# Attention scores from high and low parts of the turned queries and keys, in place of a native float32 product

**Profiler page.** The page is one execution under the profiler, slowest core; times in us unless marked ns, Lnnn a source line. Parts: engine busy times, 40 slices in busy tenths (PEclk is TensorE's granted clock), DMA queues, the critical chain, the costliest instruction groups (busy, mean ns, idle before and its releaser), DMA issues.

```text
span 948.2 us, 12500 instructions
## 1 busy us (share of the span) xinstructions
PE 928.1 (98%) x5068; PEld 800.5 (84%) x5068; DVE 724.2 (76%) x971; ACT 576.6 (61%) x730; POOL 1.4 (0%) x9
## 2 busy tenths in 40 slices
PE   4999999999999999999999999999999999999996
PEld 3898888988888888888889889888888888888885
DVE  5887898787867867767867688888878676866755
ACT  4578889764356644555345889887435564545540
POOL 0000000000000000000000000000000000000000
PEclk9999999999999999999999999999999999999998
DMA  9546444584485655566453544456756656555621
GB/s 330 159 160 200 135 156 156 185 303 166 156 266 183 200 195 178 194 201 207 157 162 122 204 159 157 132 179 192 261 177 216 229 185 203 189 179 196 202 90 45
DMA packets 118457, 174.62 MB, mean 184 GB/s; under 512 B 3968, under 2 KB 78976, under 8 KB 117888
## 3 DMA queue, kind: packets, MB, share of 16 engines
q1 hardware_dynamic: 118256, 173.79, 55.1%
q10 hardware_dynamic: 144, 0.03, 0.0%
HBM read 172.76 MB, written 1.05 MB: 183 GB/s over the span
## 4 chain that ended last, share of the span: by engine, by line
PE 97%; DVE 1%; DMA 1%; ACT 0%; SPq 0%; issue 0%; DVEq 0%
PE ring L541 16%; PE ring L543 16%; PE ring L542 16%; PE ring L594 9%; PE ring L590 9%; PE ring L593 5%; PE ring L591 5%; PE misc L543 5%; PE misc L541 5%; PE misc L542 4%; PE misc L771 2%; PE misc L809 1%; PE misc L829 1%; PE ring L714 1%; DMA sb_hb<-in_w_in_dram 1%; PE ring L725 1%
## 5 line engine op out<-in xcount | busy, mean ns | idle before, releaser
L1245 DVE TENSOR_TENSOR sb_w_lo<-sb_raw,sb_w_hi 128x2048 fp32r<-128x2048 f32 x138 | 294.7, 2148 | 67.5 <-ACT sb_w_hi L925 67.4
L925 ACT CAST sb_w_hi<-sb_raw 128x2048 fp32r<-128x2048 f32 x138 | 246.2, 1795 | 16.1 <-DMA sb_raw<-in_w_proj_rnn_dram 3.9
L541 PE MATMUL ring<-sb_w_hi,sb_x_both 128*128 128x512 f32 x272 | 108.1, 397 | 0.0
L594 PE MATMUL ring<-sb_x_both,sb_w_hi 128*128 128x512 f32 x272 | 107.6, 396 | 0.0
L590 PE MATMUL ring<-sb_x_both,sb_w_hi 128*128 128x512 f32 x272 | 107.5, 395 | 0.0
L543 PE MATMUL ring<-sb_w_hi,sb_x_both 128*128 128x512 f32 x272 | 106.1, 390 | 0.0
L542 PE MATMUL ring<-sb_w_lo,sb_x_both 128*128 128x512 f32 x272 | 106.0, 390 | 0.0
L593 PE MATMUL ring<-sb_x_both,sb_w_lo 128*128 128x256 f32 x272 | 75.7, 278 | 0.0
L591 PE MATMUL ring<-sb_x_both,sb_w_lo 128*128 128x256 f32 x272 | 75.4, 277 | 0.0
L541 PE MATMUL ring<-sb_x_both,sb_w_hi 128*128 128x256 f32 x256 | 73.0, 285 | 0.0
L543 PE MATMUL ring<-sb_x_both,sb_w_lo 128*128 128x256 f32 x256 | 72.4, 283 | 0.0
(11 more groups left out here) (223 smaller groups left out, 2085.8 us busy)
## 6 DMA issues: line engine op xcount, KB each, us to landing
sb_raw<-in_w_in_dram SPq DMA_DIRECT2D x40, 1024.0 KB, 5.2
sb_raw<-in_w_up_dram SPq DMA_DIRECT2D x34, 1024.0 KB, 5.2
sb_raw<-in_w_down_dram SPq DMA_DIRECT2D x18, 1024.0 KB, 4.9
sb_raw<-in_w_proj_attn_dram SPq DMA_DIRECT2D x8, 1024.0 KB, 5.0
sb_raw<-in_w_proj_rnn_dram SPq DMA_DIRECT2D x8, 1024.0 KB, 5.1
sb_hb<-in_w_up_dram SPq DMA_DIRECT2D x8, 1024.0 KB, 5.2
sb_raw<-in_w_out_dram SPq DMA_DIRECT2D x6, 1024.0 KB, 6.0
sb_raw<-in_w_ple_gate_dram SPq DMA_DIRECT2D x6, 1024.0 KB, 5.7
```

The lines of the kernel that those rows point to most:

```text
L541: nc.tensor.matmul(dst, lhs[0], rhs[0], start=first, stop=False)
L594: last = nc.tensor.matmul(bank_of(*key), hi[:, cols], x_both[:, k + 1], start=False, stop=k + 2 == KT)
L925: nc.scalar.copy(hi_at[home][:, at], raw_at[home][:, at]).then_inc(s_hi_part, 1)
L1245: nc.vector.tensor_tensor(lo_at[home][:, 0:size], raw_at[home][:, 0:size], hi_at[home][:, 0:size].bitcast(F32), ALU.subtract).then_inc(s_s ...
```

**Starting point.**

| quantity | before |
|---|---|
| measured time, median of 3 | 950.86 us |
| span of the profiled execution | 948.2 us |
| TensorE (PE) busy | 928.1 us, 98% |
| VectorE (DVE) busy | 724.2 us, 76% |
| ScalarE (ACT) busy | 576.6 us, 61% |
| share of TensorE in the chain that ended last | 97% |
| score products (L809) in that chain | 1% |
| TensorE busy, 85 to 165 us (attention stage of the first layer) | all of it |
| VectorE busy, 85 to 95 / 95 to 105 us | 8.77 / 8.80 of 10 us |
| granted TensorE clock, 20 to 900 us | 1.00 |

**Task.**

```python
def layer(h, i):
    z = h @ w_in[i]
    q, k, v, xr, yr, ga, gr = jnp.split(z, split_points, axis=-1)
    q = partial_rope(q.reshape(bsz, s, N_HEADS, HEAD_DIM), cos, sin)
    k = partial_rope(k.reshape(bsz, s, N_KV_HEADS, HEAD_DIM), cos, sin)
    attn = local_attention(q, k, v, attn_sink[i])
    ...

def local_attention(q, k, v, sink):
    ...
    logits = jnp.einsum('bnqhgd,bnkhd->bnhgqk', qb, kb,
                        preferred_element_type=jnp.float32) * (HEAD_DIM ** -0.5)
    logits = jnp.where(valid[None, :, None, None], logits, -1e30)
    ...
    probs = jax.nn.softmax(jnp.concatenate([logits, sink_col], axis=-1), axis=-1)[..., :-1]
    out = jnp.einsum('bnhgqk,bnkhd->bnqhgd', probs.astype(v.dtype), vb)
```

**Change tried.** The copies of the turned heads now round to fp32r (qkT is the high part). VectorE subtracts them from the misc banks and writes the low parts of the queries to a_lo and of the keys to rows of a_hi, two buffers that are otherwise unused at that point: four pairs behind the gate inputs of block ga0, the fifth behind the convolution there. Each score product becomes three fp32r products of the same size. What waited for the copies by ScalarE now waits for the low parts by VectorE.

```diff
-        qkT = sb("qkT", [P, QK_HEADS, SEQ])
+        qkT = sb("qkT", [P, QK_HEADS, SEQ], F32R)
...
+        def qk_lo_of(pair):
+            first = 2 * pair
+            if first < HEADS:
+                return a_lo[:, first:first + 2, :]
+            return a_hi[:, 0:HEADS, :].rearrange("p (g i) s -> p g i s", g=KV_HEADS)[:, :, 0, :]
...
                     if i == 4:
-                        pe.wait_ge(s_qk_ready, value("qk_ready", l, 4))
+                        pe.wait_ge(s_qk_lo_ready, value("qk_lo_ready", l, 4))
...
                 if r == 0:
-                    pe.wait_ge(s_qk_ready, value("qk_ready", l, 4))
+                    pe.wait_ge(s_qk_lo_ready, value("qk_lo_ready", l, 4))
                 else:
                     if r == TT:
-                        pe.wait_ge(s_qk_ready, value("qk_ready", l, 5))
+                        pe.wait_ge(s_qk_lo_ready, value("qk_lo_ready", l, 5))
                     pe.wait_ge(s_exp_done, value("exp_done", l, 5 * r))
+                keys = [qkT[:, HEADS + g, :], a_hi[:, GROUP * g, :]]
                 for i in range(GROUP):
-                    last = nc.tensor.matmul(misc[:, i // 2, SEQ * (i % 2):SEQ * (i % 2 + 1)],
-                                            qkT[:, GROUP * g + i, b * P:(b + 1) * P], qkT[:, HEADS + g, :],
-                                            start=True, stop=True)
+                    head = GROUP * g + i
+                    last = three(misc[:, i // 2, SEQ * (i % 2):SEQ * (i % 2 + 1)],
+                                 [x[:, head, b * P:(b + 1) * P] for x in (qkT, a_lo)], keys, True, True)
...
-                    pe.wait_ge(s_qk_ready, value("qk_ready", l, 5))
+                    pe.wait_ge(s_qk_lo_ready, value("qk_lo_ready", l, 5))
...
+            def qk_lo(l, steps):
+
+                for i in steps:
+                    dve.wait_ge(s_qk_ready, value("qk_ready", l, i + 1))
+                    pair = QK_PAIRS[i]
+                    nc.vector.tensor_tensor(qk_lo_of(pair), misc[:, min(i, 3), :].rearrange("p (h s) -> p h s", h=2),
+                                            qkT[:, 2 * pair:2 * pair + 2, :].bitcast(F32),
+                                            ALU.subtract).then_inc(s_qk_lo_ready, 1)
...
                     gate_input(l, i)
+                    if name == "ga0":
+                        qk_lo(l, range(4))
                     split_to(l, name, 1)
                     if i + 2 < 2 * RNN_BLOCKS:
                         conv(l, i + 2)
+                    if name == "ga0":
+                        qk_lo(l, [4])
                     if 2 <= i <= 5:
                         softmax_max(l, i - 2)
```

More of the change, by code:

```diff
@@ L238 @@
 PER = dict(
-    ln_step=2 * TT * LN_STEPS, ln_norm=4 * TT, x_turned=3 * 4, x_hi=3 * 4, x_ready=3 * 4,
+    qk_lo_ready=5, ln_step=2 * TT * LN_STEPS, ln_norm=4 * TT, x_turned=3 * 4, x_hi=3 * 4, x_ready=3 * 4,
     rope_step=6, qk_turned=5, qk_ready=5,
@@ L347, in hybrid_encoder @@
         s_qk_ready = sem("qk_ready")
+        s_qk_lo_ready = sem("qk_lo_ready")
         s_scores = sem("scores")
```

**Outcome.** New time over old: 1.0104, so slower.

The changed kernel takes 960.11 us (median of 4 runs, 959.86 to 961.03) against 950.83 us before: slower by 9.3 us, ratio 1.0104 with a 95% interval of 1.0089 to 1.0118. The forecast was 959.5 us.

What follows compares the result with a forecast made beforehand. The prediction took TensorE to bound the kernel: 950.86 + 8.2 (wait) - 2.3 (shorter products) = 956.8 us, and 1 to 2 us a layer for a lower clock made 959.5 us, range 955.5 to 964.0.

Steps and rivals of the forecast that it cites:

- The wait: Turn of the fifth pair: TensorE stands still 4.1 us for four subtractions behind the gate input, 8.2 us over both layers.
- The saving: Score rounds: twelve fp32r products take 1.44 us against 1.73 us, saving 0.3 us a round, 2.3 us over eight.
- The clock: Products behind the 4 us stall: the clock may fall to its lower level, costing an estimated 1 to 2 us a layer.
- VectorE's own work: VectorE's own 3.3 us a layer are covered by the delay, as TensorE is then later than VectorE.
- The strongest way to the other side: VectorE reaches the four subtractions early, its wait for ScalarE resolving differently: no stall, 948.6 us; chance 0.03 for faster.

**Why the prediction was right.**

The prediction was that the shorter score products save about 2.3 us, that TensorE loses 8.2 us waiting for VectorE, that a lower clock adds 1 to 2 us a layer, and that the kernel takes 959.5 us. It takes 960.11 us, 9.3 us more than before.

**The main cause** is the place of four subtractions in VectorE's order. They stood behind the gate inputs of a block, and TensorE, which is busy through the whole stage, had to have them to turn the next pair of heads into a PSUM bank. It stood idle for 3.96 us in each of the two layers, and its clock fell from 2.4 to 1.2 GHz behind that. With these subtractions moved ahead of the split of the gate weights and the gate inputs in VectorE's order, to a place where what they read was already there, and nothing else changed, the kernel took 949.01 us in place of 960.11 us.

**The wait: right, in place and size.** The prediction put the end of the gate input at 95.50 us and four subtractions of 2.6 us behind it, against a turn that TensorE wanted at 93.97 us, and so 4.1 us. The four took 2.4 us. Between the turns of the first four pairs and of the fifth the changed kernel needs 4.14 us more in the first layer and 4.12 us more in the second. A kernel with the wait and the subtractions but the old native products took 963.07 us, so the loss needs no new product.

**The saving: right.** The prediction read 0.12 us for a product of 256 columns from a projection that used the same kind of product, and 0.3 us saved a round. At full clock the rounds did save 0.29 us each, and a kernel with three such products for each score and no low parts took 947.86 us against 950.67 us, of which 2.3 us lie behind the first turned tiles by the traces. In the changed kernel six of the eight rounds bring it; the first round of each layer, right behind the wait, runs at half clock, its products 0.21 us apart, about 2.5 us for a round that took 1.73 us before.

**The clock: right that it falls; its size was a guess that came out.** The prediction took the fall from the end of the kernel before, where it said that the granted clock was 0.68 in the first two microseconds behind the last products. That was misread. The last product ends at 940.42 us, and the window ahead of the one that was quoted still shows full clock (length, busy (instructions), clock, DMA share, GB/s):

```profile
940.00:942.00 2.00, 0.42 (x4) 1.00 0.00 0
```

By narrower windows the clock is 1.00 until 942.5 us and falls before 943 us, over 2 us behind the last product. Read so, the row still allows a fall behind a wait of 4 us, and the fall came. Measured, the same instructions took 17.30 us behind the 4 us wait and 15.74 us behind a wait of 1.5 us, at which the clock stayed at 1.00: 1.56 us a layer. The prediction put 1 to 2 us a layer on it, and 2.7 us for both layers into its sum, without a row for the size; that this is close to the measured 3.1 us is partly luck, as in the kernel with the same wait and the old native products the low clock cost 1.7 us in one layer and 2.9 us in the other. The Trainium skill ("TensorE: Matmul & The Clock Gate", "HAM oscillation — how this bites in real kernels") describes this: long idle gaps between groups of products throttle the clock again, and each gap pays for it anew. The trace agrees, with the clock at 0.50 behind each of the two waits.

**VectorE's own work: covered, as forecast, in the changed kernel, but not free in itself.** The prediction held that the five subtractions of a layer (3.3 us by its count; VectorE was busy 5.9 us longer in both layers, so 3.0 us each) cost nothing beyond the wait, and TensorE has no other new wait there. Once the long wait was removed by moving the first four subtractions ahead, a small one appeared: 0.4 us a layer for a PSUM bank that ScalarE empties, with VectorE and ScalarE 0.6 us late. The prediction did not see this second path.

**The strongest way to the other side** was that VectorE would reach the subtractions early, for 948.6 us. It did not in the order as written, since VectorE's wait for ScalarE within the gate inputs was there in both layers (1.14 and 1.15 us before, 1.15 us in both after). With the order changed, that time very nearly came out: 949.01 us.

The sum for a layer is +4.14 us of wait, +1.56 us of low clock and four rounds of 0.29 us saved, which makes 4.5 us, and 9.1 us for two layers. The medians differ by 9.3 us, and the profiled executions by 9.1 us from the first turned tiles to the end.

**What to carry to other kernels.**

A cheaper product on the busiest engine is worth only what remains after the new step on another engine has been given its place: find in the trace when the busy engine wants the result, and put the step so that its end comes before that, best ahead of a wait that the other engine has anyway. A wait of the busy engine can cost more than its length: one of 4 us cost 5.7 us here through the clock, one of 1.5 us cost no more than itself.

**What was not expected of the hardware.**

The low clock did not last equally long behind equal waits. Behind a wait of 3.96 to 3.98 us with native score products it cost 1.7 us in one layer (clock at 0.50 from about 98.7 to 102.1 us) and 2.9 us in the other (about 566.4 to 573.2 us, of which TensorE worked from 567.23 us on), while the changed kernel lost 1.56 us in both. Nor did the fall always come at the same point: in the changed kernel it came about 0.2 and 0.6 us after TensorE had taken up work again, and in the second layer of the kernel with native products about 0.9 us before. What decides this was not found.

The first 20 us did not always take equally long either, with the change or without it. The times of the kernel before lie between 950.03 and 951.29 us, 12 of 25 below 950.4 us and 12 above 950.7 us, and the kernels with the products alone and with the subtractions moved ahead spread as widely (947.66 to 948.88 and 948.79 to 950.08 us). In the profiled executions such a difference of 1 us lies at the start. In the kernel before, eight products of 512 columns at 16.85 us took 2.11 us; in the changed one the same eight took 3.78 us, and its stages stand 1.1 us later already ahead of the first score (87.71 against 86.59 us). The first line is of the kernel before, the second of the changed one, from the timelines of TensorE:

```profile
16.85 2.11 PE L714 MATMUL ring<-sb_r_hi,sb_x_both 128*128 128x512 f32 x8 [1.59 <-ACT sb_r_hi L925]
```

```profile
16.78 3.78 PE L721 MATMUL ring<-sb_r_hi,sb_x_both 128*128 128x512 f32 x8 [0.71 <-ACT sb_r_hi L933]
```

It looks like products at the lower clock, but the granted clock in the windows there reads 1.00, so the cause of this microsecond stays open. A median can hold some of it: the products alone save 2.3 us by the traces and 2.4 us between the lowest times (950.03 and 947.66 us), but 2.8 us between the medians. A difference below 1 us between two of these kernels is therefore read from the traces behind the start, and not from the medians.
